# Expert stages that end in token rows, and one key block of the second layer computed in the first layer's tail

## The chip, the cores and the metric

One core of a Trainium2 chip runs the whole program. Its engines work side by side and meet at semaphores: TensorE (PE: matrix products and transposes into PSUM), VectorE (DVE), ScalarE (ACT), GpSimd (POOL) and SyncE (SP), which here only issues transfers. Transfers run on 16 DMA engines that all queues share. The metric is the device time of one execution in microseconds, as the median of several runs.

## The reference, cut to what matters

A trunk of two layers over 512 tokens of width 1024, in float32. Each layer adds a mixer, a cross-attention to 256 memory rows and a mixture of experts to the stream `x`; a last norm ends it.

```python
for layer in range(2):
    h = rms_norm(x, norm_mix[layer])
    x = x + (deltanet_rwkv_mixer(h, ...) if layer == 0 else hgrn2_mixer(h, ...))
    x = x + memory_cross_attention(rms_norm(x, norm_xattn[layer]), rms_norm(mem, norm_mem[layer]), ...)
    x = x + hierarchical_moe(rms_norm(x, norm_ffn[layer]), ...)
return rms_norm(x, norm_final)

def rms_norm(x, gain):
    return x * rsqrt(mean(x * x, axis=-1) + 1e-6) * gain
def memory_cross_attention(h, mem_n, wq, wkv, wo):     # k, v do not depend on the stream
    k, v = split(mem_n @ wkv, 2)
    ...
def hierarchical_moe(h, ...):                          # top-1 group, then top-2 experts in it
    y = sum over the token's two experts of gate * (silu(h @ w1) * (h @ w3)) @ w2
```

## The kernel before

**Layout.** The stream lies turned in `xT`: eight tiles of 128 features by 512 tokens. A token tile is 128 tokens; there are four (`CH`). Weights come in blocks of 1 MB (`wst`, numbered `B_...`), two at a time, in the slots `block % 2` of `ring`. The mixer's and most other projections run on split operands: a high part (VectorE or ScalarE), a low part (VectorE or GpSimd, `split_weights_pool`), and three matmuls per product (L302 to L304). SyncE fetches a block when the one two before it has been split or used; `fetch` and `load_blocks` are called in the order in which the transfers stand in its queue.

**The expert stage** (`moe_*`, once per layer). Tokens are sorted by expert into `rows_d` in HBM; pairs of row tiles are worked in turns (L2074 hidden products, L2084 outputs), VectorE and ScalarE drain, and ScalarE stores each tile of 512 KB in `rows_d`. When the last store has landed, GpSimd issues eight gathers, two for each token tile t, which land in `y1[:, t]` and `y2[:, t]` (`m_got{t}`). The tail then goes round for each t: ScalarE scales `y1` by `gate1` (L2008), VectorE adds `gate2` times `y2` (L1958), TensorE turns the rows into PSUM (L2147), VectorE adds them to `xT` (L1964), ScalarE squares the new stream (`back_square_act`, L2021), TensorE sums the squares over all features (`back_norm_pe`, L2159). In layer 0 the next block, `B_CIN`, follows: ScalarE's high part of its weights (L256), VectorE's low part (L264), the high and low parts of the stream (L281, L287), the first matmuls; `back_norm_pe` for the last t and Ln and Exp (L178, L179) come after that block. In layer 1 Ln and Exp follow at once, VectorE scales the eight feature tiles (L199), and SyncE stores each, 256 KB, in an output that the host turns.

**The HGRN stage** of layer 1 goes through 64 units (8 heads of 8) and some closing ones. In each, VectorE and GpSimd spread gates, ScalarE takes exponentials, VectorE and GpSimd multiply (L1315, L1493), TensorE computes scores (L1533), VectorE gathers them (L1333). Once per head come state products, a norm and a gate (L1338, L1354, L1355; L1497 on GpSimd). In between, `mem_ahead_pe` (L1258) computes six of the eight key and value blocks of layer 1's attention from the normed memory in `mem_ahead`: from unit 2 on, each block takes eight units, with two of its sixteen matmuls in each (four instructions), and a ninth in which ScalarE copies the result. The other two value blocks are computed in layer 0's expert stage (`v1_pe`) and kept in HBM. After HGRN, SyncE copies the six results to `proj`, fetches the two value blocks, and then fetches block `B_COUT+2` as soon as block `B_COUT` has been used.

## Time and profile before

| | |
|---|---|
| median of 3 runs | 1836.72 us (1835.66 to 1837.35) |
| the profiled execution | 1835.01 us, its span 1833.0 us |
| mean granted TensorE clock | 0.957 of full speed |
| TensorE busy | 1658.6 us, 90% of the span |
| VectorE, ScalarE, GpSimd busy | 936.5, 511.1, 475.5 us |
| HBM read, written | 206.51, 41.42 MB |

The profile shows one execution on the chip. Times are microseconds from the start of the span. A granted clock of 1.00 is 2.4 GHz, 0.50 is 1.2 GHz. Busy shares are means over stages with different limits, so they say little about what a change in one stage is worth; the chain of waits and the timelines of single stretches say more. Ends of matmuls are modelled, and spans on GpSimd are rough.

### The profile page before, as it was taken

To read this page: it belongs to the slowest core of one execution; us is meant where nothing else is said; L and a number is where in the kernel's file an instruction comes from. 1 tells how busy PE (TensorE), PEld (TensorE's weight loads), DVE (VectorE), ACT (ScalarE), POOL (GpSimd) and SP (SyncE) were. 2 spreads that over 40 slices of the span, in tenths; PEclk is the share of its full clock that TensorE was granted. 3 is DMA by queue.
4 is the path that set the end of the run, shared out by engine and by line. 5 is a ranking of instruction groups with operands and counts; after the bars stand their busy time and mean duration, and the time that the engine had idled before them with its cause. 6 is when DMAs were issued, how large, how long until landed. Compare 5 with 4: busy or idle time off the path is not lost.

```text
span 1833.0 us, 21352 instructions
## 1 busy us (share of the span) xinstructions
PE 1658.6 (90%) x8022; PEld 1239.4 (68%) x8022; DVE 936.5 (51%) x1420; ACT 511.1 (28%) x906; POOL 475.5 (26%) x293
## 2 busy tenths in 40 slices
PE   7999987599997999999999699999988899799994
PEld 5778776388875878676444488878876687554443
DVE  6878674644446423651222332778995446422223
ACT  4333235544332110320000300545542113200002
POOL 2334341043323113120000134447662222100001
PEclk9999988799999999999999899999999999899997
DMA  5222800000002342245999432221113220569984
GB/s 216 92 92 91 273 5 1 0 1 1 1 1 72 125 154 87 92 184 227 364 365 369 180 108 95 92 92 47 47 47 115 69 92 11 219 233 364 363 321 161
DMA packets 42975, 250.60 MB, mean 137 GB/s; under 512 B 3984, under 2 KB 8080, under 8 KB 25232
## 3 DMA queue, kind: packets, MB, share of 16 engines
q1 hardware_dynamic: 30448, 202.85, 30.4%
q0 software_dynamic: 7696, 29.36, 4.5%
q10 hardware_dynamic: 4752, 17.30, 2.3%
q8 instruction: 53, 0.87, 0.2%
q14 instruction: 26, 0.21, 0.0%
HBM read 206.51 MB, written 41.42 MB: 135 GB/s over the span
## 4 chain that ended last, share of the span: by engine, by line
PE 77%; DVE 11%; issue 5%; ACT 4%; DMA 2%; POOL 1%; SPq 0%; DVEq 0%; ACTq 0%; POOLq 0%
PE banks L2074 12%; PE banks L302 9%; PE banks L303 9%; PE banks L304 9%; PE banks L2084 6%; PE banks L1533 3%; PE banks L386 3%; PE banks L405 3%; PE banks L1258 2%; PE banks L2099 2%; PE banks L230 2%; PE banks L233 2%; PE banks L394 1%; PE banks L2091 1%; PE banks L1678 1%
## 5 line engine op out<-in xcount | busy, mean ns | idle before, releaser
L272 POOL TENSOR_TENSOR w_lo<-ring,w_hi 128x2048 fp32r<-128x2048 f32 x49 | 231.2, 4719 | 565.3 <-DVE w_hi L260 526.6
L302 PE MATMUL banks<-x_hi,w_hi 128*128 128x512 f32 x816 | 327.2, 401 | 26.2 <-DVE x_lo L287 18.2
L303 PE MATMUL banks<-x_lo,w_hi 128*128 128x512 f32 x816 | 321.0, 393 | 0.0
L304 PE MATMUL banks<-x_hi,w_lo 128*128 128x512 f32 x816 | 320.8, 393 | 0.0
L2074 PE MATMUL banks<-ring,proj 128*128 128x512 f32 x512 | 226.4, 595 | 0.0
L302 PEld LDWEIGHTS banks<-x_hi,w_hi 128*128 128x128 f32 x816 | 155.2, 190 | 66.6 <-DVE w_lo L250 16.5
L303 PEld LDWEIGHTS banks<-x_lo,w_hi 128*128 128x128 f32 x816 | 155.2, 190 | 34.3 <-issue 2.4
L304 PEld LDWEIGHTS banks<-x_hi,w_lo 128*128 128x128 f32 x816 | 155.1, 190 | 32.7
L2074 PEld LDWEIGHTS banks<-ring,proj 128*128 128x128 f32 x512 | 94.9, 190 | 109.3 <-issue 107.1
L355 DVE TENSOR_TENSOR proj<-banks,rstd 128x512 f32<-128x512 f32 (+1 forms) x78 | 53.4, 688 | 169.2 <-PE banks L304 155.8
L2175 POOL DMA_INDIRECT proj<-sorted_rows,smalli x16 | 15.2, 951 | 402.8 <-ACTq L2005 398.5
L2084 PE MATMUL banks<-ring,work 128*128 128x512 f32 x256 | 115.1, 592 | 0.0
L1939 DVE TENSOR_TENSOR work<-work,banks 128x256 f32<-128x256 f32 x32 | 13.4, 420 | 148.4 <-ACT work L1991 148.4
L1991 ACT ACTIVATE work<-banks 128x256 f32<-128x256 f32 x32 | 12.3, 383 | 261.5 <-PE banks L2074 261.5
L2084 PEld LDWEIGHTS banks<-ring,work 128*128 128x128 f32 x256 | 47.4, 190 | 53.6 <-issue 53.6
L442 POOL TENSOR_TENSOR ring<-ring,con 128x512 f32<-128x512 f32 x28 | 35.8, 1278 | 168.1 <-ACT ring L927 114.1
L260 DVE CAST w_hi<-ring 128x2048 fp32r<-128x2048 f32 x52 | 67.5, 1298 | 12.9 <-DMA ring<-in_wst 12.7
L442 POOL TENSOR_TENSOR hT<-hT,con 128x512 f32<-128x512 f32 x35 | 51.1, 1465 | 61.1 <-DVE hT L627 40.4
L172 ACT ACTIVATE work<-xT 128x512 f32<-128x512 f32 x40 | 23.6, 626 | 116.4 <-DVE xT L1836 77.3
L1947 DVE COPY proj<-banks 128x512 f32<-128x512 f32 x32 | 22.1, 692 | 64.6 <-PE banks L2084 64.6
L1533 PE MATMUL banks<-hT,ring 128*128 128x128 f32 (+1 forms) x304 | 40.8, 281 | 14.7 <-issue 8.8
L1533 PEld LDWEIGHTS banks<-hT,ring 128*128 128x128 f32 (+1 forms) x304 | 37.9, 193 | 21.5 <-issue 17.4
(455 smaller groups left out, 2939.7 us busy)
## 6 DMA issues: line engine op xcount, KB each, us to landing
ring<-in_wst SPq DMA_DIRECT2D x69, 1024.0 KB, 4.9
ring<-in_moe SPq DMA_DIRECT2D x32, 2048.0 KB, 9.7
ring<-in_moe SPq DMA_DIRECT2D x32, 1024.0 KB, 11.2
sorted_rows<-proj ACTq DMA_DIRECT2D x32, 512.0 KB, 9.2
proj<-sorted_rows SPq DMA_DIRECT2D x28, 512.0 KB, 4.5
sorted_rows<-con POOLq DMA_DIRECT2D x1, 12288.0 KB, 55.4
xT<-in_x SPq DMA_DIRECT2D x4, 512.0 KB, 8.6
proj<-in_wst SPq DMA_DIRECT2D x2, 1024.0 KB, 8.6
```

The costliest lines, as they stand in the source:

```text
L260: nc.vector.tensor_copy(w_hi[side(b)][:, :], ring[:, b % RING, :]).then_inc(S("w_high"), 1)
L272: nc.gpsimd.tensor_tensor(w_lo[side(b)][:, :], ring[:, b % RING, :], w_hi[side(b)][:, :], ALU.subtract).then_inc(S("w_split"), 1)
L302: nc.tensor.matmul(bk[:, :], wh[:, t, sl], high[:, t, :], start=(t == 0), stop=False)
L303: nc.tensor.matmul(bk[:, :], wh[:, t, sl], low[:, t, :], start=False, stop=False)
L304: mm = nc.tensor.matmul(bk[:, :], wl[:, t, sl], high[:, t, :], start=False, stop=(t == DT - 1))
L355: return nc.vector.tensor_tensor(tile_at(proj, base, i, b, h, first), bk[:, :], rstd, ALU.mult)
L386: mm = nc.tensor.matmul(bank[g][:, c * P:c * P + P], chunks(Cm)[:, c, :], chunks(Tt)[:, c, :], start=True, stop=True)
L405: mm = nc.tensor.matmul(bank[2 + g][:, c * P:c * P + P], chunks(TT)[:, c, :], chunks(X)[:, c, :], start=True, stop=True)
L442: nc.gpsimd.tensor_tensor(chunks(Cm), chunks(MT), over4(lvl[li]), ALU.mult).then_inc(S(f"inv_c{g}"), 1)
L1533: mm = nc.tensor.matmul(to, kc, qc, start=True, stop=True)
L2074: mm = nc.tensor.matmul(bank[2 + u][:, :], xgT[u][:, k, :], w13[u][:, k, :], start=(k == 0), stop=(k == DT - 1))
L2084: mm = nc.tensor.matmul(ybank[u][half][:, :], hidT[u][:, a, :], w2e[u][:, a, half * T:half * T + T], start=(a == 0), stop=(a == 1))
```

## The change

- **Tail.** While the rows are gathered, TensorE turns the stream `xT` to token rows in PSUM (`rows_of_stream_pe`). VectorE mixes each token tile with both gates and the stream in two instructions (`mix`). ScalarE takes the root of each row's mean square from a sum along the row (`root_of_rows_act`). In layer 1 VectorE scales the rows by root and final gain (`scaled`), and SyncE stores four tiles of 512 KB (`finish_sync`); the output is no longer turned. The gain comes as a row, fetched to all partitions at the start of the stage. In layer 0 TensorE turns the rows back (`back_pe`), and VectorE and ScalarE copy half of each to `xT`; after block `B_CIN` the roots come to `rstd` as a product of ones with a diagonal (`roots_*`).
- **Key block K1.** The first key block of layer 1 becomes block 35 (`B_K1`), so `B_CIN` and what follows up to `B_KV1` move up by one and `AHEAD` falls to 5. `k1_pe` computes it in layer 0's tail, after three token tiles of the stream have been turned; ScalarE copies it out and stores it in HBM. SyncE fetches the normed memory at the start of that stage and K1's weights after the first hidden product of the last turn.
- **HGRN.** Five blocks are spread over units 1 to 60, with a pause in every third unit.
- **After HGRN.** The fetch of block `B_COUT+2` stands ahead of the copies to `proj`; K1 is fetched from HBM behind them.

```diff
-B_IN, B_AOUT, B_XA0, B_CIN = 0, 15, 19, 35
-B_KV1, B_COUT, B_XA1, B_V1 = 51, 57, 53, 69
+B_IN, B_AOUT, B_XA0, B_K1, B_CIN = 0, 15, 19, 35, 36
+B_KV1, B_COUT, B_XA1, B_V1 = 52, 57, 53, 69
-AHEAD = 6
+AHEAD = 5
...
         def mem_ahead_pe(pe, u):
-            b, part = divmod(u - 2, 9)
-            if not 0 <= b < AHEAD or part == 8:
+            b, part = divmod(u - 1, 12)
+            if not 0 <= b < AHEAD or part % 3 == 2:
                 return
-            n = B_KV1 + b
+            n, part = B_KV1 + b, part - part // 3
...
             drain_scaled(dve, N_MIX1, B_CIN, 8, 0)
+            dve.wait_ge(S("mem_in"), 128)
...
+        def k1_pe(pe):
+            pe.wait_ge(S("mem_in"), 112)
+            pe.wait_ge(S(f"weights{B_K1 % RING}"), (B_K1 // RING + 1) * 16)
+            w = ring[:, B_K1 % RING, :].rearrange("p (k n) -> p k n", k=DT)
+            for h in range(2):
+                pe.wait_ge(S(f"tile_free{h}"), B_K1 + 1)
+                for k in range(DT):
+                    mm = nc.tensor.matmul(bank[6][:, h * M:h * M + M], w[:, k, h * P:h * P + P], mem_ahead[:, k, :],
+                                          start=(k == 0), stop=(k == DT - 1))
+                mm.then_inc(S(f"tile_ready{h}"), 1)
+        def k1_act(act):
+            act.wait_ge(S("tile_ready1"), B_K1 + 1)
+            for h in range(2):
+                nc.scalar.activation(k1_out[:, h * M:h * M + M], bank[6][:, h * M:h * M + M],
+                                     ACT.Copy).then_inc(S(f"tile_free{h}"), 1)
+            for h in range(2):
+                act.wait_ge(S(f"tile_free{h}"), 2 + B_CIN)
+            act.dma_start(k1_d, k1_out).then_inc(S("mem_in"), 16)
...
+        def rows_of_stream_pe(pe, L):
+            for t in range(CH):
+                if L == 0 and t == CH - 1:
+                    k1_pe(pe)
+                    for h in range(2):
+                        pe.wait_ge(S(f"tile_free{h}"), 2 + B_CIN)
+                for k in range(DT):
+                    mm = nc.tensor.transpose(turned_back(t)[:, k * P:k * P + P], xT[:, k, t * P:t * P + P], ident)
+                mm.then_inc(S("m_back"), 1)
+        def back_pe(pe):
+            for t in range(CH):
+                pe.wait_ge(S("m_mixed"), t + 1)
+                for k in range(DT):
+                    mm = nc.tensor.transpose(turned_back(t)[:, k * P:k * P + P], y1[:, t, k * P:k * P + P], ident)
+                mm.then_inc(S("m_back"), 1)
+        def root_of_rows_act(act, step, L, t):
+            act.wait_ge(S("m_mixed"), CH * L + t + 1)
+            step(nc.scalar.activation(y2[:, t, :], y1[:, t, :], ACT.Square, accum_out=summed[:, t:t + 1]))
+            step(nc.scalar.activation(lnc[:, t:t + 1], summed[:, t:t + 1], ACT.Ln, bias=eps6, scale=1.0 / D))
+            nc.scalar.activation(rcol[:, t:t + 1], lnc[:, t:t + 1], ACT.Exp, scale=-0.5).then_inc(S("m_scaled"), 1)
+        def finish_act(act, step, L):
...
+            for t in range(CH):
+                if L == 0 and t == CH - 1:
+                    back(t)
+                root_of_rows_act(act, step, L, t)
+                if L == 0 and t < CH - 1:
+                    back(t)
+        def finish_dve(dve, step, L):
+            def mix(t):
+                dve.wait_ge(S(f"m_got{t}"), 32 * (L + 1))
+                dve.wait_ge(S("m_back"), 2 * CH * L + t + 1)
+                step(nc.vector.scalar_tensor_tensor(out=y1[:, t, :], in0=y1[:, t, :], scalar=gate1[:, t:t + 1], in1=turned_back(t),
+                                                    op0=ALU.mult, op1=ALU.add))
+                nc.vector.scalar_tensor_tensor(out=y1[:, t, :], in0=y2[:, t, :], scalar=gate2[:, t:t + 1], in1=y1[:, t, :],
+                                               op0=ALU.mult, op1=ALU.add).then_inc(S("m_mixed"), 1)
...
+            def scaled(t):
+                dve.wait_ge(S("m_scaled"), CH + t + 1)
+                nc.vector.scalar_tensor_tensor(out=y1[:, t, :], in0=y1[:, t, :], scalar=rcol[:, t:t + 1], in1=final_gain,
+                                               op0=ALU.mult, op1=ALU.mult).then_inc(S("m_added"), 1)
+            if L == 1:
+                dve.wait_ge(S("par_in"), 32)
             for t in range(CH + 1):
                 if t < CH:
+                    mix(t)
                 if t > 0:
+                    (back if L == 0 else scaled)(t - 1)
...
+        def roots_dve(dve):
+            dve.wait_ge(S("m_scaled"), CH)
+            for t in range(CH):
+                ins = nc.vector.tensor_scalar(roots[:, t, :], ident, rcol[:, t:t + 1], None, ALU.mult)
+            ins.then_inc(S("norm_squared"), DT)
+        def roots_pe(pe):
+            pe.wait_ge(S("norm_squared"), DT * (N_MIX1 + 1))
+            for t in range(CH):
+                mm = nc.tensor.matmul(bank[4][:, t * P:t * P + P], ones, roots[:, t, :], start=True, stop=True)
...
         def moe_sync(sp, L, fetch):
...
+            if L == 0:
+                sp.wait_ge(S("mem_in"), 96)
+                sp.dma_start(mem_ahead, mem1_d.rearrange("p (k n) -> p k n", n=M)).then_inc(S("mem_in"), 16)
+            else:
+                sp.dma_start(final_gain, fin_d[0:1, :].broadcast_to([P, D])).then_inc(S("par_in"), 16)
             sp.wait_ge(S("m_spread"), 16 * 8 * (L + 1))
...
+            if L == 0:
+                sp.wait_ge(S("m_h"), 2 * turns + 1)
+                fetch(0, B_K1)
             sp.wait_ge(S("m_items_done"), L + 1)
...
-            load_blocks(B_KV1 + 2, 6)
+            load_blocks(B_KV1 + 2, 5)
+            load_blocks(B_COUT + 2, 1)
             sp.wait_ge(S("c_done"), CHEADS)
             sp.wait_ge(S("tile_free1"), 2 + B_COUT)
...
             sp.dma_start(proj[:, 12:16, 0:M], v1_rows).then_inc(S("mem_in"), 16)
-            load_blocks(B_COUT + 2, 1)
+            sp.dma_start(proj[:, 0:2, 0:M], k1_d.rearrange("p (k n) -> p k n", n=M)).then_inc(S("mem_in"), 16)
             load_blocks(B_COUT + 3, 3)
```

On ScalarE, layer 1 now begins with the high part of `B_CIN`, `split_stream_act` and `roots_act` (a copy from PSUM to `rstd`); `high_part_act` itself is unchanged. `back_square_act` and `back_norm_pe` are gone, and so is the final `norm_dve`.

## Rows read from the trace of the kernel before

**Rows 1.** The page, part 4: shares of the chain that ended last, by engine.

```profile
PE 77%; DVE 11%; issue 5%; ACT 4%; DMA 2%; POOL 1%; SPq 0%; DVEq 0%; ACTq 0%; POOLq 0%
```

**Rows 2.** Chain in order of time, the end: start us, us, what.

```profile
1794.40 2.63 DMA sorted_rows<-proj
...
1824.87 5.39 DVE hT L199 x8
```

**Rows 3.** Timeline, the last tail: start, us, engine, line, operation, [idle before, releaser].

```profile
1803.68 1.15 ACT L2008 ACTIVATE proj<-proj,small 128x1024 f32<-128x1024 f32 x1 [7.48 <-DMA proj<-sorted_rows,smalli]
...
1804.93 1.28 DVE L1958 SCALAR_TENSOR_TENSOR proj<-proj,small 128x1024 f32<-128x1024 f32 x1 [10.70 <-ACT proj L2008]
...
1806.86 1.15 ACT L2008 ACTIVATE proj<-proj,small 128x1024 f32<-128x1024 f32 x1 [2.03 <-DMA proj<-sorted_rows,smalli]
...
1810.72 1.05 ACT L2021 ACTIVATE work<-xT 128x1024 f32<-128x1024 f32 x1
```

**Rows 4.** One line's instructions, L2331: durations ns min/median/max, first and last start.

```profile
L2331 ACT ACTIVATE small<-banks,con x2: 263/264/266, 804.7 to 1575.6; 128x4 f32<-128x4 f32 x2
```

**Rows 5.** Timeline, the first layer's tail.

```profile
1033.27 1.15 ACT L2008 ACTIVATE proj<-proj,small 128x1024 f32<-128x1024 f32 x1 [7.58 <-DMA proj<-sorted_rows,smalli]
...
1039.09 1.97 PE L2147 MATMUL banks<-con,proj 128*128 128x128 f32 x8 [1.26 <-DVE proj L1958]
...
1044.24 1.04 PE L2147 MATMUL banks<-con,proj 128*128 128x128 f32 x8
```

**Rows 6.** Chain in order of time, first tail, and one memory part of HGRN.

```profile
1001.70 10.48 PE banks L2074 x24
...
1022.96 0.70 DVE proj L1947
...
1047.75 1.81 ACT w_hi L256
...
1313.60 0.86 PE banks L1258 x4
```

**Rows 7.** Stretches: us, busy PE, PEld, DVE, ACT, POOL; PEclk, DMA share, GB/s.

```profile
1250.00:1362.00 112.00, 104.51 (x732) 92.44 (x731) 102.41 (x167) 62.05 (x126) 72.62 (x91) 1.00 0.14 48
1362.00:1381.00 19.00, 13.64 (x89) 13.03 (x88) 13.74 (x23) 7.16 (x16) 6.71 (x9) 0.82 0.17 56
1416.00:1422.00 6.00, 5.92 (x14) 4.67 (x15) 1.10 (x1) 0.00 (x0) 4.56 (x2) 0.50 0.49 175
```

**Rows 8.** Timeline, HGRN, TensorE: the matmuls that end a head's stall.

```profile
1331.07 1.13 PE L1533 MATMUL banks<-hT,ring 128*128 128x128 f32 x8 [1.26 <-issue]
...
1349.96 1.13 PE L1533 MATMUL banks<-ring 128*128 128x128 f32 x8 [1.56 <-issue]
...
1369.60 1.13 PE L1533 MATMUL banks<-hT,ring 128*128 128x128 f32 x8 [3.50 <-issue]
```

**Rows 9.** Waits, 1250 to 1362: who for whom, us in total, times, longest.

```profile
DVE ring L1333 <- PE banks L1533: 4.6, 9, 1.2
...
DVE ring L1346 <- PE banks L1540: 1.5, 3, 0.5
```

**Rows 10.** Groups by form, VectorE, 1250 to 1362: busy us, mean ns, idle before.

```profile
L1355 DVE TENSOR_TENSOR work<-work,proj 128x512 f32<-128x512 f32 x5 | 7.3, 1450 | 0.2
...
L1338 DVE TENSOR_TENSOR proj<-proj 128x512 f32<-128x512 f32 x6 | 4.2, 692 | 0.2
```

**Rows 11.** Timeline after HGRN: SyncE's issues, VectorE's high part of B_COUT+2, TensorE.

```profile
1397.73 0.68 SPq L2273 DMA_DIRECT2D proj<-ring  x1
...
1400.48 78.96 SPq L2237 DMA_DIRECT2D ring<-in_wst  x8
...
1410.21 1.23 DVE L260 CAST w_hi<-ring 128x2048 fp32r<-128x2048 f32 x1 [9.04 <-DMA ring<-in_wst]
...
1416.08 0.80 PE L302 MATMUL banks<-x_hi_c,w_hi 128*128 128x512 f32 x1 [4.70 <-POOL w_lo L272]
```

**Rows 12.** The page, part 6: DMA issues: KB each, median us to landing.

```profile
ring<-in_wst SPq DMA_DIRECT2D x69, 1024.0 KB, 4.9
```

More of the change, by code:

```diff
@@ L1262, in mem_ahead_act @@
         def mem_ahead_act(act, u):
-            b, part = divmod(u - 2, 9)
-            if not 0 <= b < AHEAD or part != 8:
+            b, part = divmod(u - 1, 12)
+            if not 0 <= b < AHEAD or part != 11:
                 return
@@ L1962, in moe_dve @@
-                    for half in range(2):
-                        dst = back_half(t - 1, half)
-                        nc.vector.tensor_tensor(dst, dst, chunks(back_bank(t - 1, half)[:, :]), ALU.add).then_inc(S("m_added"), 1)
-            dve.wait_ge(S("m_added"), 2 * CH * (L + 1))
+                    (back if L == 0 else scaled)(t - 1)
+            if L == 0:
+                dve.wait_ge(S("m_added"), 2 * CH)
+        roots = chunks(W[0])
+        def roots_dve(dve):
[3 more added lines that the diff above has]
+            ins.then_inc(S("norm_squared"), DT)
@@ L2140, in moe_pe @@
             pe.sem_inc(S("m_items_done"), 1)
-            for t in range(CH):
-                pe.wait_ge(S("m_mixed"), CH * L + t + 1)
-                if t == 3:
-                    pe.wait_ge(S("m_added"), 2 * (CH * L + 1))
-                for k in range(DT):
-                    mm = nc.tensor.transpose(back_bank(t, k // 4)[:, (k % 4) * P:(k % 4) * P + P], y1[:, t, k * P:k * P + P], ident)
-                mm.then_inc(S("m_back"), 1)
-                if t > 0:
-                    back_norm_pe(pe, L, t - 1)
-            if L == 1:
-                back_norm_pe(pe, L, CH - 1)
-        def back_norm_pe(pe, L, t):
-            pe.wait_ge(S("norm_squared"), DT * N_END[L] + 2 * (t + 1))
-            cols = slice(t * P, t * P + P)
-            for k in range(DT):
-                mm = nc.tensor.matmul(bank[7][:, cols], ones, work[:, k, cols], start=(k == 0), stop=(k == DT - 1))
-            if t == CH - 1:
-                mm.then_inc(S("norm_summed"), 1)
+            rows_of_stream_pe(pe, L)
+            if L == 0:
+                back_pe(pe)
         def moe_pool(pool, L):
@@ L2222, in load_blocks @@
             def load_blocks(first, count):
-                before = first - RING
-                was_split = before in BEFORE
                 def load(i, b):
-                    if was_split:
+                    if b - RING in BEFORE:
                         sp.wait_ge(S("w_split"), BEFORE[b - RING] + RING * i + 1)
@@ L2262, in _ @@
                     S("mem_in"), 16)
-            moe_sync(sp, 0)
+            moe_sync(sp, 0, fetch)
             sp.wait_ge(S("m_got2"), 32)
@@ L2520, in pack @@
             kv = blocks(f["xa_wkv"][L])
-            wst += [blocks(f["c_w_in"][0]), kv[:AHEAD], blocks(f["c_w_out"][0])]
-            last = kv[AHEAD:]
+            wst += [kv[:1], blocks(f["c_w_in"][0]), kv[1:1 + AHEAD], blocks(f["c_w_out"][0])]
+            last = kv[1 + AHEAD:]
         else:
@@ L2540, in program @@
     v1 = nc.dram_tensor("v1_tail", (P, 4 * M), F32, kind="Internal").ap()
[L2541 removed]
+    k1 = nc.dram_tensor("k1_head", (P, 2 * M), F32, kind="Internal").ap()
+    build(nc, ins["wst"], ins["moe13"], ins["moe2"], ins["par"], ins["con"], ins["x"], ins["mem"], ins["fin"], out, rows, mem1, v1, k1)
 def kernel(**inputs):
```

88 lines of the change are left out of this document (43 added, 45 removed).

## The prediction

> **What bounds the kernel now.** I read the chain of waits first, by engine: TensorE carries 77% of the span, so most stages are worth only what they take off TensorE [rows 1]. Next the same chain in order of time, to find the stretches that TensorE does not carry. Four matter here. At the very end, after the last expert rows have left (a store of 2.63 us from 1794.40), TensorE has only turning and norm work, and the chain goes over gathers, ScalarE and VectorE to eight final-norm instructions of together 5.39 us from 1824.87 [rows 2]. The first layer's expert stage has the same tail, from the landing of its rows at 1033.2 [rows 5] to the mixer. Third, the HGRN stage (1231 to 1400), where the six key and value blocks are computed: TensorE looks full there (104.5 of 112 us), but VectorE is about as full (102.4 of 112) [rows 7]. Fourth, at 1416, TensorE waits 4.70 us for the weights of block B_COUT+2 [rows 11] and then runs at half clock [rows 7].
>
> **The last tail.** Before: ScalarE scales, VectorE mixes, TensorE turns, VectorE adds, ScalarE squares, TensorE sums, then Ln, Exp and the eight norm instructions, which end at 1824.87 + 5.39 = 1830.26; the span ends 2.74 later, with the last store. After: the stream is turned to token rows early. These 32 transposes (8 take 1.04 to 1.97 us [rows 5], so 4.2 to 7.9) start when the last rows are drained, just before 1794.4, and the first gathered rows land at 1803.7 [rows 3], so even slow ones end in time and cost the path nothing. Then VectorE works in order: mix(0), mix(1), scaled(0), mix(2), scaled(1), mix(3), scaled(2), scaled(3). A mix is two instructions on 128x1024, a scaled one; each 1.28 us by the same form in this tail [rows 3]. One in a mix reads PSUM, which this form does not do in the trace; a PSUM read of half that width takes 0.70 [rows 6], so I take 1.28 and for the range up to 0.12 more for each of four. The first two landings are 1803.7 and 1806.9 [rows 3], the others 3 us apart at most: mix(0) ends 1806.3, mix(1) 1809.5, scaled(0) 1810.8, mix(2) 1813.4, scaled(1) 1814.7, mix(3) 1817.3 (its rows have been there since 1812.9 or earlier). The chain then goes over ScalarE: Square 1.05 [rows 3], then three small instructions (reading the sum column, Ln, Exp) of 0.26 each by the Ln of the router [rows 4], and gaps of 0.1: 1.9 us, to 1819.2. scaled(2) fits in between, scaled(3) ends at 1820.5. The last store is 512 KB instead of 256; a 512 KB store took 2.63 [rows 2], so I allow 0.3 more than before: 3.0. End 1823.5 instead of 1833.0: **-9.5** (-8.3 to -10.3). The gain row comes by a 512 KB fetch that SyncE issues ahead of its wait for the spread rows; VectorE asks for it behind all expert turns, so it costs nothing.
>
> **The first tail.** VectorE again in order, from the landing at 1033.2 [rows 5]: mix(0) 1035.9, mix(1) 1038.7, back(0) 0.7, mix(2) 1042.0, back(1), mix(3) 1045.3, back(2) 1046.0. Token tile 3 is turned back (1.04 to 1.97 us), copied on both engines (0.7), and ScalarE does the root (1.9) before it comes to the high part of block B_CIN: about 1047.6 + 1.9 = 1049.5. Before, that instruction began at 1047.75 [rows 6]. From there on the chain is the same: high part, low part, first x_lo, first matmul. So **+1.7** (+1.0 to +3.5). After that block 16 norm matmuls of 128 columns become 8 on the diagonal: **-1.0**, by eight in 1.04 [rows 5]. Sum +0.7.
>
> K1 lies in this tail. Its 16 matmuls have the form of the memory matmuls, four instructions in 0.86 us [rows 6]: 32 instructions, 6.9 us. TensorE is free from 1023.7 [rows 6]; 24 transposes (3.1), K1 to 1033.9, ScalarE's two copies to 1034.7, transposes of tile 3 to 1035.8. Queued behind K1's waits on TensorE are the transposes of tile 3, whose rows are mixed at 1042.7, and back_pe(0), wanted from 1035.9: cover of 7 us for the one, 0.1 for the other. At half clock (13.9 us) K1 would hold back_pe by 5 to 7 us and the tail would grow by 3 to 4; TensorE is busy up to 1023, so I take full clock. ScalarE waits for K1 ahead of root(0), wanted at 1035.9, with the same cover. The K1 weights are fetched after the first hidden product of the last pair, which is the first two thirds of a piece of 10.48 us from 1001.70 [rows 6], so at 1009, when SyncE has no expert load left; 10 us of landing still leave 8. The fetch of the memory rows (1 MB) waits in SyncE's queue for v_tail's store, behind which TensorE's first hidden product waits too, and SyncE's next load waits for that product: free. The 256 KB store of K1 falls among the gathers: 1.3 us by half of the 2.63 [rows 2] if it displaced them fully, of which mix(2) feels at most 1 (in the range), mix(3) nothing. VectorE's new wait for this store stands behind eight projection blocks. K1's way back is one more issue in SyncE's queue ahead of block 60; see below.
>
> **The HGRN stage.** In units 8 to 54, 42 memory parts become 31: 11 parts of 0.86 [rows 6], 9.5 us less for TensorE. But VectorE waited for TensorE only 4.6 and 1.5 us in that stretch [rows 9]; about 6 is the most that can come. And the one stretch that shows thinner memory work speaks against it: from stall to stall, 1331.07 to 1349.96 with seven memory parts took 18.89 us, 1349.96 to 1369.60 with five took 19.64, while the stall grew from 1.56 to 3.50 [rows 8]. There VectorE's own work was late. I take half of the 6, as VectorE does wait elsewhere: **-3** (+1 to -6). In the last head the clock fell: 0.82 granted on average in 1362 to 1381 [rows 7], TensorE having stood idle 3.50 us there. That is 1.2 instead of 2.4 GHz for 0.36 of 19 us, 3.4 us of full-rate work lost. Three parts now lie in that head's gaps (units 56, 58, 59); I take half: **-1.5** (0 to -3.4).
>
> There is a reason to distrust the -3: L1355 takes 1.45 us on average, L1338 of the same shape 0.69 [rows 10]; the first falls where GpSimd runs L1497, the second beside nothing of GpSimd's. The Trainium skill, "SBUF — State Buffer", section "Who interferes with whom", says that VectorE instructions with two SBUF inputs and GpSimd instructions that read SBUF exclude each other, the later one waiting the other out. By that, less TensorE work takes away none of the locked time; the trace's stretched instruction agrees.
>
> **Block B_COUT+2.** Before, its fetch is issued at 1400.48 behind the copies of 2 MB (issued from 1397.73) and lands at 1410.2. VectorE's high part (1.2) follows, GpSimd's low part (4.6, to TensorE's start at 1416.08), and TensorE has stood idle for 4.70 [rows 11]. It then takes 5.9 us for 14 instructions at 0.50 granted [rows 7], that is 1.2 GHz; at 2.4 they take half, so 2.8 are lost. After, the fetch goes first in SyncE's queue. It waits for block B_COUT, as before at 1400.4, and the copies now stand behind that wait, 2.7 us later than now. An undisturbed fetch lands in 4.9 [rows 12]: 1405.4, high part 1406.7, low part 1411.3; TensorE ends block 58 at 1411.4. Idle and slow start go: 4.7 + 2.8 - 0.2 = **-7.3** (-7.5; -3 if the copies, issued 0.4 us later, share the engines and cost it 4 us of landing). Next late is block 60, now behind the copies and K1's way back: it landed by 1410.2 + 4.9 at most, now 2.7 later, 1417.8; split at 1423.6 at the latest, wanted at 1422.3, so 1.3 at worst. The copies themselves are wanted only after three more blocks.
>
> **Sum:** -9.5 + 0.7 - 3 - 1.5 - 7.3 = -20.6. The profiled execution took 1835.0 (span 1833.0 and 2.0 around it), so 1814.4; the median of the runs is 1.7 above it, so I predict **1816**.
>
> **Rivals.** (a) The lock rules HGRN: body and last head give nothing, -16.1: 1820.6. For it: the 19.64 us stretch; against: VectorE's 6 us of waits. (b) The copies hold up the fetch after all: that term is 0 to -3, 1820 to 1823.5. For it: they are issued 0.4 us behind; against: they used to be ahead. (c) The change doesn't do what it says, K1 isn't hidden (late weights, half clock): +4, 1820. Against: the times above. (d) All terms come in at their best: -10.3, 0, -9.4, -7.5, that is -27.2, 1809.5. (e) Slower: thinner memory work lets the clock fall in every HGRN head as in the last, 3.4 us each. Seven heads cost 24 against -16.1 elsewhere: 1836.7 + 7.9 = 1844.6. It passes the time before from five heads on. For it: the last head; against: the other stalls would come to about 2.2 us, and 1.26 to 1.56 [rows 8] never brought it.
>
> The Trainium skill, "TensorE: Matmul & The Clock Gate", section "Part 4: PE-mode transpose", says that transposes do not count as busy for the clock. The first tail loses the norm matmuls that stood between its transposes. Before, eight transposes took 1.97 at the tail's start and 1.04 once such matmuls had run [rows 5], which agrees; by the rule that tail ends 0.9 later, inside its range.
>
> **How the numbers follow.** Forecast 0.52 (1812 to 1819.5), (a) 0.22, (b) 0.09, (c) 0.05, (d) 0.07, (e) 0.05. From 1809 to 1823 leaves out (e), the far half of (b) and the edges of (c) and (d), under 0.2 in all. A measurement tells about 0.2% (3.7 us) from no change: all but (e) are faster, and (e) in four heads only would be the same: faster 0.93, same 0.03, slower 0.04.
>
> **What would show it.** The last VectorE instruction ends some 17 us after the first gathered rows, the span 3 after it; the first mixer matmul comes 1 to 3 us later than now, counted from the first landing; K1's matmuls end before the second rows land; HGRN heads of 18.0 to 18.5 us, the clock granted in full to the last head; no gap between blocks 58 and 59. Wrong if HGRN heads show granted clocks near 0.8, if K1 still runs when the third rows land, or if block 59's fetch takes more than 7 us.

## The result, and the profile after

Beside the kernel before on one chip the changed kernel took **1822.38 us** (median, 1818.34 to 1826.77) against 1835.66: ratio 0.9935, 95% interval 0.991 to 0.996. Two later repeats gave 0.9918 (0.9886 to 0.995) and 0.9932 (0.9918 to 0.9945). So it is faster, by 11 to 15 us, where 20.6 were forecast; by the first ratio 1836.7 becomes 1824.8, above the range's end of 1823.

To see where the time went I cut each execution at seven landmarks of the timelines: the last VectorE drain of the first layer's expert rows; the first mixer matmul (L302); HGRN's first scores; the first matmul of block 58; the first later matmul of the query blocks that waits for its weights; the last VectorE drain of the second layer's rows; the end of the span. In us:

| stretch | before, three profiles | after, first profile | after, a profile at the median (`e11`) | forecast |
|---|---|---|---|---|
| up to the first layer's rows (only fetches added) | 1023.7, 1024.1, 1027.1 | 1023.9 | 1025.3 | 0 |
| first tail | 29.2, 29.9, 29.7 | 31.8 | 31.7 | +1.7 |
| mixer blocks | 181.9, 182.0, 181.9 | 181.8 | 181.8 | -1.0 |
| HGRN | 165.1, 164.7, 164.9 | 161.5 | **164.5** | -4.5 |
| output blocks | 59.8, 59.5, 57.9 | 53.9 | 53.5 | -7.3 |
| second layer, attention and experts | 334.6, 334.6, 333.0 | 334.6 | 335.1 | 0 |
| last tail | 38.8, 38.9, 38.7 | 28.8 | 28.9 | -9.5 |
| span | 1833.0, 1833.7, 1833.2 | 1816.2 | 1820.8 | -20.6 |

Against the mean of the three profiles before, the changed stretches sum to -16.5 in the first profile and to -13.9 in the one at the median. HGRN alone differs by 3.0 us between these two executions of one kernel.

The chain of waits by engine, which answers to [rows 1], moved by one point at most for each engine; what changed has to be read by stage.

```profile
PE 76%; DVE 12%; issue 5%; ACT 3%; DMA 2%; POOL 2%; SPq 0%; DVEq 0%; ACTq 0%; POOLq 0%
```

**The last tail**, timeline of VectorE, which answers to [rows 3]: first mix, second mix, last scaled tile.

```profile
1797.31 1.28 DVE L2024 SCALAR_TENSOR_TENSOR proj<-proj,small,banks 128x1024 f32<-128x1024 f32 x1 [9.89 <-DMA proj<-sorted_rows,smalli]
...
1800.08 1.28 DVE L2024 SCALAR_TENSOR_TENSOR proj<-proj,small,banks 128x1024 f32<-128x1024 f32 x1 [0.16 <-DMA proj<-sorted_rows,smalli]
...
1811.87 1.28 DVE L2035 SCALAR_TENSOR_TENSOR proj<-proj,small,hT 128x1024 f32<-128x1024 f32 x1 [0.58 <-ACT small L2004]
```

VectorE works 15.8 us from the first landing (1797.31 to 1811.87 + 1.28 = 1813.15) and the span ends 3.05 later. An instruction that reads PSUM at 128x1024 takes 1.28 like the others.

**The first tail**, timelines of TensorE, VectorE and ScalarE together, beside [rows 5, 6].

```profile
1026.65 7.07 PE L1760 MATMUL banks<-gates,ring 128*128 128x256 f32 x32
...
1037.26 1.28 DVE L2024 SCALAR_TENSOR_TENSOR proj<-proj,small,banks 128x1024 f32<-128x1024 f32 x1 [1.09 <-DMA proj<-sorted_rows,smalli]
...
1043.22 1.97 PE L1997 MATMUL banks<-con,proj 128*128 128x128 f32 x8 [1.54 <-DVE proj L2026]
...
1046.33 1.97 PE L1997 MATMUL banks<-con,proj 128*128 128x128 f32 x8 [1.14 <-DVE proj L2026]
...
1048.34 0.60 ACT L2010 ACTIVATE xT<-banks 128x512 f32<-128x512 f32 x1 [2.52 <-PE banks L1997]
...
1050.44 1.89 ACT L256 ACTIVATE w_hi<-ring 128x2048 fp32r<-128x2048 f32 x1
...
1055.66 0.76 PE L302 MATMUL banks<-x_hi,w_hi 128*128 128x512 f32 x1 [7.36 <-DVE x_lo L287]
...
1068.98 1.05 PE L2059 MATMUL banks<-work,con 128*128 128x128 f32 x8
```

K1 runs at full clock and is done at 1033.72, as worked out. But VectorE waits 1.09 us for the second rows, the last two groups of transposes back take 1.97 each, the high part begins at 1050.44 and not at 1049.5, and the first block lasts 13.3 us (1055.66 to 1068.98), where it lasted 12.6 before (1052.88 to 1065.48).

**HGRN**: stretches (us, busy time of PE, PEld, DVE, ACT, POOL, then PEclk), answering to [rows 7]; the matmuls that end TensorE's four longest stalls between 1250 and 1385, answering to [rows 8]; VectorE's waits for TensorE from 1250 to 1362, answering to [rows 9]; L1355 of [rows 10], now L1356.

```profile
1306.00:1324.00 18.00, 15.15 (x96) 13.46 (x95) 15.45 (x24) 7.72 (x18) 9.48 (x13) 0.91 0.15 49
1324.00:1343.00 19.00, 16.29 (x113) 15.07 (x113) 16.32 (x28) 8.97 (x19) 11.64 (x15) 0.91 0.03 11
...
1362.00:1381.00 19.00, 16.17 (x109) 14.51 (x107) 13.93 (x24) 7.60 (x18) 8.32 (x10) 0.91 0.10 28
```

```profile
1276.18 1.13 PE L1534 MATMUL banks<-hT,ring 128*128 128x128 f32 x8 [2.18 <-issue]
...
1312.47 1.35 PE L1534 MATMUL banks<-hT,ring 128*128 128x128 f32 x8 [2.85 <-issue]
...
1332.90 1.32 PE L1534 MATMUL banks<-hT,ring 128*128 128x128 f32 x8 [2.25 <-issue]
...
1370.35 1.22 PE L1534 MATMUL banks<-hT,ring 128*128 128x128 f32 x8 [2.83 <-issue]
```

```profile
DVE ring L1334 <- PE banks L1534: 5.5, 6, 2.2
DVE ring L1347 <- PE banks L1541: 1.0, 2, 0.5
```

```profile
L1356 DVE TENSOR_TENSOR work<-work,proj 128x512 f32<-128x512 f32 x5 | 6.3, 1261 | 0.2
```

With eleven parts less in units 8 to 54, VectorE waits for TensorE as long as before (6.5 us, 6.1 then), in fewer and longer waits. The clock, full from 1250 to 1362 before, now falls to half twice there, behind the stalls of 2.85 and 2.25 us (1306 to 1324 and 1324 to 1343, 0.91 each); behind that of 2.18 it does not. In the last head, 1362 to 1381, it is 0.91 where it was 0.82.

**The output blocks**, timelines of SyncE's issues, VectorE and TensorE, answering to [rows 11].

```profile
1399.48 0.34 SPq L2316 DMA_DIRECT2D ring<-in_wst  x1
1399.92 0.68 SPq L2353 DMA_DIRECT2D proj<-ring  x1
...
1406.17 1.23 DVE L260 CAST w_hi<-ring 128x2048 fp32r<-128x2048 f32 x1 [6.00 <-DMA ring<-in_wst]
...
1412.11 0.50 PE L302 MATMUL banks<-x_hi_c,w_hi 128*128 128x512 f32 x1 [1.74 <-POOL w_lo L272]
```

The fetch lands 6.6 us after its issue and not 4.9 (VectorE begins on it 0.1 later), and TensorE still waits 1.74 us. The slow start is gone, and block 60 brings no gap.

### The profile page after: what moved, and what is told of

The parts are those of the page before. It is cut to its first block, busy times and chain, and to the rows that moved or that the text cites. A ratio compares the mean times of both kernels' runs of the same rounds, so it can differ in the third digit from the quotient of the medians.

```text
span 1816.2 us, 21170 instructions
## 1 busy us (share of the span) xinstructions
PE 1644.4 (91%) x7934; PEld 1225.0 (67%) x7934; DVE 934.6 (51%) x1416; ACT 506.9 (28%) x923; POOL 475.6 (26%) x293
## 4 chain that ended last, share of the span: by engine, by line
PE 76%; DVE 12%; issue 5%; ACT 3%; DMA 2%; POOL 2%; SPq 0%; DVEq 0%; ACTq 0%; POOLq 0%
PE banks L2166 12%; PE banks L302 9%; PE banks L303 9%; PE banks L304 9%; PE banks L2176 6%; PE banks L386 3%; PE banks L405 3%; PE banks L1534 2%; PE banks L2191 2%; PE banks L230 2%; PE banks L233 2%; PE banks L394 1%; PE banks L2183 1%; PE banks L1258 1%; PE banks L1679 1%
## 5 line engine op out<-in xcount | busy, mean ns | idle before, releaser
L302 PE MATMUL banks<-x_hi,w_hi 128*128 128x512 f32 x816 | 327.5, 401 | 30.6 <-DVE x_lo L287 22.6
L302 PEld LDWEIGHTS banks<-x_hi,w_hi 128*128 128x128 f32 x816 | 155.5, 191 | 71.2 <-DVE w_lo L250 16.6
L1967 DVE COPY proj<-banks 128x512 f32<-128x512 f32 x32 | 22.1, 691 | 64.6 <-PE banks L2176 64.6
## 6 DMA issues: line engine op xcount, KB each, us to landing
ring<-in_moe SPq DMA_DIRECT2D x32, 1024.0 KB, 11.4
```

Source lines behind the costliest of these rows:

```text
L302: nc.tensor.matmul(bk[:, :], wh[:, t, sl], high[:, t, :], start=(t == 0), stop=False)
```

## The experiments

Three theories were open: that some terms were mis-sized by mechanisms of their own (copies beside the fetch, ScalarE's order, K1's store), that TensorE's clock falls where work was taken away, and that VectorE, with GpSimd, sets HGRN whatever TensorE does. `e5` to `e9`, `e12`, `e14` and `e15` are one execution each, and every stage below is read from one profile of its run.

**The changed kernel again (`e1_again`), and its HGRN stage (`e2`, `e3`).** `e2_filler` adds to `mem_ahead_pe`, in five units without a part, two matmuls that add zero:

```diff
+            if u in (9, 15, 33, 39, 57):
+                h = part // 6
+                for k in range(2):
+                    nc.tensor.matmul(bank[6][:, h * M:h * M + M], con[LOWER, C_SEL:C_SEL + P], con[LOWER, C_ID:C_ID + M],
+                                     start=False, stop=False)
+                return
```

`e3_parts_at_waits` keeps the 40 parts and places them by a list:

```diff
+        PART_UNITS = [1, 2, 4, 6, 7, 8, 9, 10, 12, 14, 15, 16, 17, 18, 20, 22, 24, 25, 26, 28, 30, 31, 32, 33,
+                      36, 38, 39, 40, 41, 42, 44, 46, 48, 49, 50, 52, 54, 55, 56, 57]
-            b, part = divmod(u - 1, 12)
-            if not 0 <= b < AHEAD or part % 3 == 2:
+            if u not in PART_UNITS:
...
```

> The changed kernel unaltered, to see another execution of it: its five times lie between 1818.3 and 1826.8 us, and only the fastest has a profile. Measured from the first score matmul of HGRN to the first matmul of block 58, the stage took 165.1 us before and 161.5 in the profiled execution after. Theory C (the clock falls in some HGRN heads because the thinner memory work leaves TensorE longer waits, and how often varies): an execution that is 3 to 8 us longer has its HGRN stage longer by about as much, with more stretches of 0.8 to 0.9 granted. Theory V (VectorE with the GpSimd lock sets the pace of HGRN, the clock is a side show): the HGRN stage stays within 1 us of 161.5 and the extra time lies elsewhere.

> In units 9, 15, 33, 39 and 57, where the memory work pauses right before a head's wait, TensorE gets two matmuls that add zeros to the running sum (0.87 us each time, 4.3 in all). Theory C: the clock does not fall in these heads, HGRN takes 155 to 160 us, the median is 3 to 8 us under the changed kernel's, spread under 4 us. Theory V: the clock may stay up, but HGRN stays at 160 to 163 us, and the median within 2 us of the changed kernel's.

> The same 40 memory parts, placed in the units next to each head's wait (levels 7, 0, 1, 2, 4 and 6) and kept out of those in which TensorE has state and norm matmuls (3 and 5), by a list of units. Theory C: no falls of the clock, HGRN 153 to 159 us, median 4 to 9 us under the changed kernel's. Theory V: TensorE's waits shrink but VectorE needs as long, HGRN 160 to 163 us, median within 2 us.

Measured: HGRN 161.4 us again in the repeat, 158.7 with 4.3 us of TensorE work **added**, 157.2 with the same work in other places. The medians, 1819.22, 1815.24 and 1816.75, are 0.9918, 0.9896 and 0.9895 of the kernel before with intervals that overlap, so the gain is shown for the stage, not for the whole; `e3` was expected to gain 4 to 9 us and gained 2.5. The whole stage as one stretch, for the changed kernel, the filler and the parts at waits:

```profile
1237.40:1398.90 161.50, 146.25 (x945) 123.67 (x945) 144.17 (x231) 84.82 (x171) 97.33 (x117) 0.96 0.10 34
```

```profile
1237.30:1396.00 158.70, 148.97 (x965) 124.34 (x965) 144.39 (x231) 84.84 (x171) 97.64 (x117) 0.98 0.10 34
```

```profile
1242.30:1399.60 157.30, 141.99 (x945) 119.52 (x945) 148.82 (x231) 84.58 (x171) 98.07 (x117) 0.99 0.10 35
```

In `e3` VectorE's waits for TensorE in 1250 to 1362 are

```profile
DVE ring L1337 <- PE banks L1537: 0.6, 2, 0.3
```

So with the clock up and the parts in these places VectorE hardly waits, and it sets the stage at about 157 us. How far the clock makes the difference to the changed kernel's 161.5 shows best below, where the same code ran at three clocks.

The repeat's span was 2.4 us longer although its changed stretches were alike, as its theory V expected: its first stretch took 1028.6 us. From 300 to 400, far ahead of the change, the two executions show

```profile
300.00:400.00 100.00, 75.21 (x460) 58.69 (x461) 51.01 (x86) 54.84 (x90) 17.95 (x14) 0.85 0.00 1
```

```profile
300.00:400.00 100.00, 75.23 (x425) 59.14 (x423) 50.91 (x86) 53.67 (x87) 17.93 (x14) 0.80 0.00 0
```

(the first profile, then the repeat: 0.85 and 0.80 granted). This part of the spread is none of the change's.

**Half of the memory work left out (`e12`).** This asks the HGRN question the other way round: of each part's two products one is not computed.

```diff
-            for k in (2 * (part % 4), 2 * (part % 4) + 1):
+            for k in (2 * (part % 4) + 1,):
...
```

> Each of the 40 memory parts in the HGRN stage issues one of its two products (half of them are left out, 17 us of TensorE's work at 0.86 us a part), in the same places. If TensorE's work bounds the stage: 157 us or less instead of 161 to 161.5. If VectorE (and its sharing with GpSimd) bounds it in every head: 161 to 161.5 still. If the granted clock does (thinner work lets it fall more often, as the added work and the parts at waits showed the other way): more windows under 1.00 and 162 to 167.

Measured: 170.3 us, 8.8 more than with all of the work.

```profile
1238.70:1408.90 170.20, 140.98 (x864) 120.39 (x865) 148.57 (x231) 84.55 (x171) 97.98 (x117) 0.87 0.09 32
```

TensorE's stalls grow to 3.8 us and more, and the eight matmuls behind them, 1.13 us at full clock, run at half:

```profile
1318.22 2.05 PE L1534 MATMUL banks<-hT,ring 128*128 128x128 f32 x8 [3.87 <-issue]
```

VectorE's and GpSimd's busy times are those of `e3`, and TensorE has less to do; what is worse is the granted clock, 0.87 for 0.99. Neither TensorE's amount of work nor VectorE explains a longer stage from less work; the forecast's rival (e) was this mechanism.

**The kernel before twice more (`e14`, `e15`), the changed kernel a third time (`e11`).**

> The kernel before, unaltered, profiled again. Theory (its HGRN stage varies less than that of the changed kernel, whose memory work is thinner): 165.1 us again within 1, with the clock's fall in the last heads only; the first part up to the first layer's rows 1021 to 1029. Rival (it varies as much): 163 to 168, and then the HGRN term can only be given as a range.

> The kernel before once more, for the same question: 165.1 us within 1, or 163 to 168.

> The changed kernel once more, unaltered, beside the one with all edits. Theory (its executions differ by the course that the granted clock takes in the first layer, code that the change does not touch): profile with a first part of 1023 to 1029 us up to the last drain of the first layer's rows, the stages of the change within 1 us of the earlier profiles, ratio to the kernel before 0.991 to 0.9935. Rival (the stages of the change differ from run to run): they move by more than 2 us together.

Measured: before, HGRN took 164.7 and 164.9 us, that is 165.1 within 0.4. After, the same HGRN code took 161.5, 161.4, 161.4, 161.0, 161.4 and 161.3 in six profiles (those here and below in which HGRN is untouched), 163.0 in `e7`, and 164.5 in `e6` and in `e11`. The stage in `e7` and in `e11`, whose profile is the execution at its median (1822.94 us):

```profile
1234.70:1397.70 163.00, 147.56 (x945) 125.09 (x945) 144.48 (x231) 84.81 (x171) 97.64 (x117) 0.95 0.10 33
```

```profile
1238.80:1403.30 164.50, 149.18 (x945) 126.50 (x945) 144.61 (x231) 84.84 (x171) 97.34 (x117) 0.94 0.10 33
```

The rival expected of `e11`, that the change's own stretches differ between executions by over 2 us, held; my theory that only the first layer does fell. The same code took 161 us at 0.96, 163.0 at 0.95 and 164.5 at 0.94, with VectorE's busy time the same: the stage's length goes with the clock. That the denser work of before held it steadier is not shown, as three executions are few, and six of the nine after lie as close together.

**The block fetch (`e4`, `e8`).** `e4` puts the fetch of `B_COUT+2` back behind the copies and K1's way back; `e8` puts the next block's fetch ahead of the copies too, which moves them from 0.4 to 0.9 us behind the first fetch:

```diff
 e4
-            load_blocks(B_COUT + 2, 1)
...
             sp.dma_start(proj[:, 0:2, 0:M], k1_d.rearrange("p (k n) -> p k n", n=M)).then_inc(S("mem_in"), 16)
+            load_blocks(B_COUT + 2, 1)
 e8
-            load_blocks(B_COUT + 2, 1)
+            load_blocks(B_COUT + 2, 2)
...
-            load_blocks(B_COUT + 3, 3)
+            load_blocks(B_COUT + 4, 2)
```

> The fetch of block B_COUT+2 back behind the three copies, all else as changed. From the first matmul of block 58 to that of block fx+9 it was 59.8 us before and 53.9 after, which I put down to the order of these transfers: then here it is 59.5 to 62 (K1's way back now also stands ahead of the fetch), with a wait of 4.5 to 7 us ahead of block 59, and the median 5.5 to 8 us above the changed kernel's. If the gain came from elsewhere (parity of the blocks, earlier end of HGRN): 53 to 56 and no change of the median.

> The 2 MB of copies stand behind the fetch of block B_COUT+3 too, not only of B_COUT+2. Theory (the copies issued 0.4 us behind it stretched the fetch of block B_COUT+2 from 4.9 to 6.6 us): it lands in 4.9 to 5.2, TensorE's wait of 1.74 us ahead of block 59 falls to 0.2 or less, and the four output blocks' stage takes 52.2 us instead of 53.9. With the fetch of B_COUT+3 0.5 us behind it in their place, 52.2 to 53.9 is left open if that one stretches it as well. Rival (the fetch takes 6.6 us alone, by its place in the ring): 53.9.

Measured for the four output blocks' stretch: 58.7 us with the copies first, 53.9 as changed, 52.3 with them behind both fetches. VectorE's and TensorE's rows of `e4`:

```profile
1413.70 1.23 DVE L260 CAST w_hi<-ring 128x2048 fp32r<-128x2048 f32 x1 [9.20 <-DMA ring<-in_wst]
...
1419.57 0.53 PE L302 MATMUL banks<-x_hi_c,w_hi 128*128 128x512 f32 x1 [4.90 <-POOL w_lo L272]
```

and SyncE's and VectorE's of `e8`:

```profile
1402.42 0.81 SPq L2316 DMA_DIRECT2D ring<-in_wst  x2
...
1407.46 1.23 DVE L260 CAST w_hi<-ring 128x2048 fp32r<-128x2048 f32 x1 [4.35 <-DMA ring<-in_wst]
```

From issue to VectorE's start it is 5.04 us with 1 MB of weights 0.4 us behind the fetch, 6.69 with the copies there; to landing, 4.9 to 5.0 in the three runs with the order of `e8` and 6.1 to 6.6 in the ten profiles with that of the change. TensorE has no wait left between blocks 58 and 59. The order of the queue is worth 4.8 us (58.7 to 53.9; 59.5 to 62 was expected of `e4`), and moving the copies back once more 1.6. Whether it is the half microsecond or the kind of transfer that spares the fetch in `e8` is open.

**The first tail (`e5`, `e7`, `e9`, `e6`).** `e5` moves one call in ScalarE's order, `e7` moves K1's store behind the whole of `finish_act`, `e9` leaves out fourteen of K1's sixteen matmuls, `e6` gives TensorE filler:

```diff
 e5
                 if L == 0 and t == CH - 1:
+                    high_part_act(act, B_CIN)
                     back(t)
...
-                    high_part_act(act, B_CIN)
 e7
-            act.dma_start(k1_d, k1_out).then_inc(S("mem_in"), 16)
...
+            if L == 0:
+                act.dma_start(k1_d, k1_out).then_inc(S("mem_in"), 16)
 e9
-                for k in range(DT):
+                for k in range(1):
...
 e6
                 mm.then_inc(S("m_back"), 1)
+                for i in range({2: 1, 3: 12}.get(t, 0)):
+                    nc.tensor.matmul(bank[0][:, 0:256], ident, con[:, 0:256], start=True, stop=True)
```

> ScalarE makes the high part of block B_CIN's weights ahead of its copy and root of token tile 3, in the 2.52 us in which it waits for TensorE's transposes in the changed kernel. Theory (the first tail is a chain over ScalarE: copy, root, high part, x_hi, and the order on ScalarE sets it): from the last drain of the first layer's expert rows to the first mixer matmul 30.0 us instead of 31.8 and 31.9. Rival (the block's weights land too late, or x_lo on VectorE ends last anyway): 31.5 to 32. All other stages as before.

> K1's store of 256 KB is issued behind the whole first tail instead of among the gathers of the expert rows. Theory (the store holds up the second gather, whose landing at 1037.26 gave VectorE 1.09 us of waiting, and all that follows on VectorE is one chain): that wait goes, and the first tail takes 30.8 us instead of 31.8. Rival (the gather ends there by itself): the wait stays between 0.9 and 1.3, the tail at 31.5 to 32.

> K1's sixteen matmuls are cut to two (fourteen are left out, so one key block is incomplete); its copies, its store and all waits stay. Theory (K1 is hidden behind the landing of the rows): TensorE is done 6 us earlier and stands idle instead; from the first landing to the first mixer matmul 22.1 us as in the changed kernel, or up to 1 us more if the idle time costs clock. Rival (K1 holds up the turned stream rows of tile 3, the roots or the turning back): 1 to 4 us less.

> Thirteen matmuls of 256 columns on constants, into a bank that nobody reads, behind the transposes of token tiles 2 and 3: work for TensorE while it waits for the first mixer block (the removed norm matmuls used to lie there). Theory (the missing microsecond at the norm matmuls is TensorE's clock: the first block starts at 1.2 GHz because nothing but transposes and idling is ahead of it): the first B_CIN block, 13.3 us from its first matmul to the next work in the changed kernel and 12.6 in the kernel before, takes 11.6 to 12.6, and its first 3 us show a granted clock over 0.8 instead of 0.50. Rival (the block waits for its x_lo chunks, 0.66 us each on VectorE): it stays at 13.3 with a full clock. If the filler runs into the block, its first matmul comes up to 2 us later.

`e5`: the tail takes 30.1 us, where it took 31.5 to 32.1 in the seven profiles of runs that leave it as changed and whose rows landed in time. ScalarE takes the high part while it would wait; what it now waits for is the block's weights:

```profile
1047.34 1.91 ACT L256 ACTIVATE w_hi<-ring 128x2048 fp32r<-128x2048 f32 x1 [2.21 <-DMA ring<-in_wst]
```

`e7`: VectorE waits 0.39 us for the second rows (1.09 as changed), and the tail takes 31.4:

```profile
1034.21 1.28 DVE L2025 SCALAR_TENSOR_TENSOR proj<-proj,small,banks 128x1024 f32<-128x1024 f32 x1 [0.39 <-DMA proj<-sorted_rows,smalli]
```

For the second and third rows together it waits 0.4 us here, and 0.9 and 0.1 in `e10` and `e13`, which also store late; with the store among the gathers it waits 1.0 to 1.5 in ten profiles. So the store is felt, but the tail's 31.4 is hardly below the 31.5 to 32.1 above: the whole microsecond expected did not come.

`e9`: K1 nearly gone, and the tail takes 32.5 us, not less. From the first landing to the first mixer matmul it is 20.8 us, 1.3 less than the 22.1 expected, which is where the rival lay. But the first rows landed 2 us later in that execution (1035.51), and K1's store had left 5.6 us sooner, so the second rows were there and the waits of 1.09 and 0.11 us for rows are missing; from the second mix on the chain is as long as before (1038.07 to 1056.27, 18.2; 1037.26 to 1055.66, 18.4 with all of K1). And in the changed kernel TensorE, done with K1 and the last tile's rows, waits for VectorE's first mix:

```profile
1036.22 1.09 PE L1997 MATMUL banks<-con,proj 128*128 128x128 f32 x8 [0.59 <-DVE proj L2026]
```

K1's matmuls are hidden. In `e6`, `e9` and `e12` the rows landed 11.4 to 11.8 us after the last drain, elsewhere 9.6 to 10.2; the last store had landed 4.2 to 5.0 us after that drain and not 2.9 to 3.1, and why is open.

`e6`: the first mixer block, from its first matmul to the norm matmuls behind it, takes 11.0 us (1061.82 to 1072.81) instead of 13.3. Its first 3 us, and those of the changed kernel and the one before:

```profile
1061.80:1064.80 3.00, 2.98 (x13) 2.50 (x14) 3.00 (x5) 1.60 (x3) 0.00 (x0) 1.00 0.91 317
```

```profile
1055.60:1058.60 3.00, 2.94 (x7) 2.39 (x8) 3.00 (x5) 1.64 (x3) 0.00 (x0) 0.50 0.91 300
```

```profile
1052.90:1055.90 3.00, 3.00 (x9) 2.35 (x10) 3.00 (x5) 2.50 (x4) 0.00 (x0) 0.62 0.91 287
```

1.00, 0.50 and 0.62 granted. The norm matmuls that the change took out of the tail had thus served the clock as well: without them the block starts at 1.2 GHz, after transposes and a 7.36 us wait, and with filler in their place at 2.4. (The tail of `e6` is 34.0 us long, but its rows landed 2.1 later; from there to the first matmul it is 22.1 us, as in the changed kernel.)

**All together (`e10`), and with filler in HGRN (`e13`).** `e10` is `e3`, `e5`, `e7`, `e8` and `e6` with nine filler matmuls for thirteen. `e13` adds four zero-adding matmuls ahead of the longest wait of seven heads:

```diff
+            def fill():
+                for i in range(4):
+                    nc.tensor.matmul(bank[6][:, h * M:h * M + M], con[LOWER, C_SEL:C_SEL + P], con[LOWER, C_ID:C_ID + M],
+                                     start=False, stop=False)
...
+            at_wait = u > 8 and u % UN == 1
+            if at_wait and part % 4:
+                fill()
...
+            if at_wait and part % 4 == 0:
+                fill()
```

> All at once on the changed kernel: memory parts at the units where TensorE waits, the high part of B_CIN ahead of tile 3's copy and root, K1's store behind the tail, one filler matmul behind tile 2 and eight behind tile 3, both block fetches ahead of the copies. If the stages are worth what each alone showed (first tail 1.7 and 0.6, first block 2.3, HGRN 4.3, output blocks 1.6) and add up: 10.5 us under the changed kernel, about 1809. If the tail's edits overlap (the first block's clock is paid once, high part and store sit on the same chain): 8 us, 1811 to 1813. If the clock falls elsewhere instead: 1815 or more.

> The kernel with all edits, and in seven heads 1.7 us of zero-adding matmuls ahead of TensorE's longest wait (1.70 to 2.17 us, at each head's third unit). Theory (those waits let the clock fall in some executions, and VectorE sets the length of a head as long as it does not): the granted clock is 1.00 throughout the heads, the HGRN stage takes 157 to 157.5 us instead of 160.1, the time is 2 to 3 us under that of the kernel with all edits, about 1809. Rival (the filler delays the scores behind it): 161 us or more, 1812 or more.

Measured: `e10` **1811.35 us**, beside 1822.94 for the changed kernel and 1833.77 for the one before on the same chip, 0.9881 (0.9866 to 0.9896); `e13` 1811.80, 0.9879 (0.9863 to 0.9896). In `e10`, which came out as expected if the tail's edits overlap (1811 to 1813), the first tail takes 27.7 us, the mixer blocks 179.4, the output blocks 52.3. The tail is 4.1 us shorter than in the changed kernel, where `e5` and `e7` alone gave 1.7 and 0.4: the block's weights, for which the high part waits 2.21 us in `e5`, landed 21.1 us after the last drain here and 24.4 there. HGRN takes 160.1 at 0.97, where `e3` with the same placement had 157.2 at 0.99: that placement holds the clock in one of two executions, with stalls of the same length (1.70 to 2.17 us) in both. So a stall's length alone does not decide whether the clock falls. In `e13` it takes

```profile
1234.40:1392.50 158.10, 154.98 (x1000) 130.18 (x1001) 147.66 (x231) 84.95 (x171) 97.80 (x117) 0.99 0.10 34
```

at full clock in every head past the first. The stage is 2.0 us shorter, where 2.6 to 3.1 was expected; the median is not shorter. In that profile the first stretch took 1027.1 us (1024.1 in `e10`) and the last tail 30.7 (28.9): its rows landed 11.7 us after the last drain instead of 9.9, the same late landing as above. I can't tell the two kernels apart by their times.

## Why the prediction was wrong, and where it was right

Three of its steps failed: how HGRN answers to less TensorE work, the 4.9 us for the fetch, and three small terms of the first tail. Against the three profiles before, `e11` misses the forecast by 6.7 us (-13.9 for -20.6): 4.1 in HGRN, 1.7 in the output blocks, 1.3 in the first tail, less 0.4 gained in the last. The first profile misses it by 4.1: 1.1, 2.1 and 1.4, less 0.5.

**HGRN (-4.5 forecast; -3.4 in the first profile, -0.4 in `e11`) failed in its steps.** The step "I take half of the 6" asked how much of VectorE's waiting for TensorE less work would take away. The step "in the last head the clock fell ... I take half" treated the clock as a matter of the last head, and the other heads were set aside since their stalls "would come to about 2.2 us". In fact the waiting hardly changed (6.1 to 6.5 us), since thinner work gave stalls of 2.85 us ahead of 1312.47 and 2.25 of 1332.90, behind which TensorE ran at 1.2 GHz for part of the head. In the last head half of the clock's loss went in the first profile (0.82 to 0.91) and nothing in `e11`, where the stretch from 1324 to 1343 shows 0.82 too: the prediction's own sign of being wrong. Rival (e) had the mechanism, but all or nothing, 3.4 us in each of seven heads; the runs show it in part of the heads and varying from execution to execution, and why equal stalls bring it in one and not in another is open. With the clock up the stage gave 7.7 us (`e3`), more than the two terms together.

Rival (a), the lock, does not set the changed kernel's stage: edits of TensorE's work alone took it from 161.5 to 157.2 us, where (a) had them give nothing. The means of [rows 10] mix two cases: L1355 took 1.64 us in four of five heads before, and takes it in three of five now, each time with GpSimd's L1497 (now L1498) begun just ahead of it; in the other heads it takes 0.69. The Trainium skill, "SBUF — State Buffer", section "Who interferes with whom", says that VectorE instructions with two SBUF inputs and GpSimd's reads shut each other out. The stretched instruction agrees with that; the difference between the runs does not hang on it, as `e3` has the same mean (1.26).

**Block B_COUT+2 (-7.3; -5.2 and -5.6): the term "an undisturbed fetch lands in 4.9" was mis-sized.** It was disturbed: 6.6 us, TensorE waits 1.74 and not nothing. That is rival (b) in part, 1.7 us of the 4 that I gave it. The rest of the step held: the slow start went, block 60 brought no gap, and the 4.9 to 5.0 us to landing in `e8`, `e10` and `e13` show that the figure was right for a fetch with the copies further behind. The stretch itself was 59.8 us in the profile that the forecast stood on, and 59.1 in the mean of the three.

**The first tail (+0.7; +2.1 and +2.0 with the mixer blocks).** The chain was right, its three small terms were not: the second rows were waited for (1.09 us, where I had only mix(2) feel the store), tile 3's transposes took the slow end (1.97), and of the "-1.0" for the norm matmuls 0.2 was left, as the block ahead of them grew by 0.7. The last two are one cause, the clock. The Trainium skill, "TensorE: Matmul & The Clock Gate", section "Part 4: PE-mode transpose", says that transposes don't count as busy for the clock in the way that matmuls do. With transposes and idle time alone on TensorE from 1040 to 1055, those transposes stayed at 1.97, which agrees; the idle time might do the same, and no run here parts the two. That K1 is hidden held; rival (c) fell with `e9`.

**The last tail (-9.5; -10.0 and -9.9) held**: VectorE's order, 1.28 for an instruction with PSUM, the root behind ScalarE, and 3.0 for the last store (3.05). VectorE's part is 1.0 us shorter than worked out (15.8 for 16.8), as the second rows land 2.8 us behind the first, where 3.2 was taken, and as some of its instructions follow each other by 1.20 us; the first rows land half a microsecond later.

Last, 1 to 2 us between the sums and the ratio lie in the two stretches to which the change only adds fetches (0.4 and 1.0 in `e11`); stretches like these also differ by that much between executions of one kernel. The forecast stood on one profile before; the two others agree with it in HGRN and both tails, and differ by 1.9 in the output blocks.

## What to carry to other kernels

Before taking side work off TensorE in a stage that another engine bounds, look at the granted clock there: in this stage taking out half of it cost 8.8 us, and adding zero-adding matmuls gained 2.8. A transfer that is put first in a queue need not be alone: copies issued 0.4 us behind it stretched this one by 1.2 to 1.7 us, so try the bulk behind the next wanted transfer too. Once such a change stands, read the engine orders again: the 2.5 us in which ScalarE waited ahead of its last copy could take the next stage's first step, and the tail was 1.7 us shorter.

## What the hardware showed that I had not expected

The same HGRN code took 161.0 to 164.5 us in nine executions, its granted clock 0.96 to 0.94, and a stall of 2.17 us was followed by half clock in `e10` and not in `e3`, with the same HGRN code. In the first layer, 300 to 400 us, which the change leaves alone, one execution was granted 0.85 and another 0.80, and by the end of that stretch of work they stood 4.7 us apart (1023.9 and 1028.6). A 1 MB fetch landed in 4.9 to 5.0 us with another 1 MB of weights issued 0.4 us behind it, and in 6.1 to 6.6 with copies of 2 MB there.
